# The other half's output products before the second head's queries and scores, and two batches of dots before its choice of places

### Which function is being tuned?

```python
h = h + merged @ w_out[l]                                   # "output products"
h = h + memory_cross_attention(rms_norm(h, norm_cross[l]), ...)
h = h + peer_ffn(rms_norm(h, norm_ffn[l]), ...)
...
q = (xt @ w_q).reshape(T, H, 2, PEER_DKEY // 2)              # "queries"
s = jnp.einsum('thcd,hcnd->thcn', q, sub_keys)               # "scores"
top_s, top_i = lax.top_k(s, K)                               # K = 16
cand = (top_s[:, :, 0, :, None] + top_s[:, :, 1, None, :]).reshape(T, H, K * K)
best_s, best_j = lax.top_k(cand, K)                          # "choice of places"
expert = jnp.take_along_axis(cand_i, best_j, axis=-1)
g = jax.nn.softmax(best_s, axis=-1)
act = jax.nn.gelu(jnp.einsum('cd,chkd->chk', xc, u_tab[ec])) # "dots"
out = jnp.einsum('chk,chkd->cd', gc * act, v_tab[ec])        # "row products"
```

### What does the change do?

On TensorE, r01 and r11 now stand before the fourth set of queries (q00c) and before the scores of the second head (key00b). These two become a piece of the chain behind batch 0, and with them their copies on ScalarE (qp00c, s00b). The other head's queries q10a move from before batch 0 to behind batch 1, and the next pieces up to the scores sc1 partly move one batch back. On VectorE the dots of batches 0 and 1 come before the second head's choice (select_first(1)), with the addition of r11's product (h11) between them; inside that choice batches 2 and 3 are now dotted. ScalarE's exponential for the second head moves from batch 2 to batch 4.

```diff
-                                   "pt0", "pv0", "w00", "w10", "tp0", "a11", "q00a", "key00a", "q00b", "tx1", "q00c", "r01", "key00b", "r11"])
+                                   "pt0", "pv0", "w00", "w10", "tp0", "a11", "q00a", "key00a", "tx1", "q00b", "r01", "r11", "q00c", "key00b"])
...
-                                     "qp00a", "s00a", "qp00b", "x1", "qp00c", "s00b", "exp00"])
+                                     "qp00a", "s00a", "x1", "qp00b", "exp00", "qp00c", "s00b"])
...
-        CHAIN_PE = {-1: "q10a", 1: "q10b", 2: "key10", 3: "tz1", 5: "cq1a", 6: "cq1b", 8: "sc1", 9: "q20a", ...
+        CHAIN_PE = {0: "key00b", 1: "q10a", 2: "q10b", 3: "key10", 4: "tz1", 6: "cq1a", 7: "cq1b", 8: "sc1", 9: "q20a", ...
...
-        CHAIN_ACT = {2: "qp10", 3: "s10", 5: "z1", 8: "cqt1", ...
+        CHAIN_ACT = {0: "s00b", 3: "qp10", 4: "s10", 6: "z1", 8: "cqt1", ...
...
             keys_pe(pe, 0, 5, (0, 1)).then_inc(*l_pe.up("key00a"))
-            heads_pe(pe, "pq0", 0, 3, (2,), range(2, 8)).then_inc(*l_pe.up("q00b"))
             pe.wait_ge(*l_dve.at("sx11"))
             turn_half_pe(pe, SGA[:, 1, :], (6, 7), l_pe.up("tx1"))
-            pe.wait_ge(*l_act.at("qp00b"))
-            heads_pe(pe, "pq0", 0, 3, (3,)).then_inc(*l_pe.up("q00c"))
+            heads_pe(pe, "pq0", 0, 3, (2,), range(2, 8)).then_inc(*l_pe.up("q00b"))
             pe.wait_ge(*l_act.at("x1"))
             out_pe(pe, "o20", 1, 1).then_inc(*l_pe.up("r01"))
-            pe.wait_ge(*l_act.at("qp00c"))
-            keys_pe(pe, 0, 0, (2, 3)).then_inc(*l_pe.up("key00b"))
             out_pe(pe, "o21", 1, 2).then_inc(*l_pe.up("r11"))
...
         def chain_pe(pe, name):
-            if name == "tz1":
+            if name == "key00b":
+                pe.wait_ge(*l_act.at("qp00b"))
+                heads_pe(pe, "pq0", 0, 3, (3,)).then_inc(*l_pe.up("q00c"))
+                pe.wait_ge(*l_act.at("qp00c"))
+                keys_pe(pe, 0, 0, (2, 3)).then_inc(*l_pe.up("key00b"))
+            elif name == "tz1":
...
         def peer_pe(pe):
             pe.wait_ge(*l_dve.at("id64"))
-            chain_pe(pe, CHAIN_PE[-1])
+            pe.wait_ge(*l_act.at("s00a"))
...
         def chain_act(act, name):
-            if name == "z1":
+            if name == "s00b":
+                act.wait_ge(*l_pe.at("q00c"))
+                queries_evac(act, 3, (3,)).then_inc(*l_act.up("qp00c"))
+                act.wait_ge(*l_pe.at("key00b"))
+                keys_evac(act, 0, 0, 0, (2, 3)).then_inc(*l_act.up("s00b"))
+            elif name == "z1":
...
             for b in range(len(SIZES)):
-                if b == 2:
+                if b == 4:
                     exp_first_act(act, 1, p_act)
...
             added(dve, 1, 0, 1).then_inc(*l_dve.up("h10"))
             gates_first(dve, 0)
+            dots(dve)
+            dve.wait_ge(*l_pe.at("r11"))
+            added(dve, 1, 1, 2).then_inc(*l_dve.up("h11"))
+            dots(dve)
             select_first(dve, 1)
             shifted_first(dve, 1)
-            dve.wait_ge(*l_pe.at("r11"))
-            added(dve, 1, 1, 2).then_inc(*l_dve.up("h11"))
             gates_first(dve, 1)
```

More of the change, by code:

```diff
@@ L1852, in program @@
                                      "h10", "h11"])
-        CHAIN_PE = {-1: "q10a", 1: "q10b", 2: "key10", 3: "tz1", 5: "cq1a", 6: "cq1b", 8: "sc1", 9: "q20a", 10: "q20b", 12: "key20", 13: "pt1",
+        CHAIN_PE = {0: "key00b", 1: "q10a", 2: "q10b", 3: "key10", 4: "tz1", 6: "cq1a", 7: "cq1b", 8: "sc1", 9: "q20a", 10: "q20b", 12: "key20", 13: "pt1",
                     15: "pv1", 17: "w1a", 18: "w1b", 21: "tp1", 22: "q30a", 23: "q30b", 25: "key30", 26: "q01a", 27: "q01b", 29: "key01",
                     30: "q11a", 31: "q11b", 33: "key11", 34: "q21a", 35: "q21b", 37: "key21", 38: "q31a", 39: "q31b", 41: "key31"}
-        CHAIN_ACT = {2: "qp10", 3: "s10", 5: "z1", 8: "cqt1", 11: "soft1", 12: "qp20", 13: "s20", 15: "cpt1", 17: "ot1", 23: "p1", 25: "qp30",
+        CHAIN_ACT = {0: "s00b", 3: "qp10", 4: "s10", 6: "z1", 8: "cqt1", 11: "soft1", 12: "qp20", 13: "s20", 15: "cpt1", 17: "ot1", 23: "p1", 25: "qp30",
                      26: "s30", 29: "qp01", 30: "s01", 33: "qp11", 34: "s11", 37: "qp21", 38: "s21", 41: "qp31", 42: "s31"}
         CHAIN_DVE = {7: "meanc1", 11: "neg1", 13: "soft1", 21: "w1", 25: "means1"}
-        k_pe, k_act = Steps(sem("k_pe"), CHAIN_PE.values()), Steps(sem("k_act"), CHAIN_ACT.values())
+        k_pe = Steps(sem("k_pe"), [n for n in CHAIN_PE.values() if n != "key00b"])
+        k_act = Steps(sem("k_act"), [n for n in CHAIN_ACT.values() if n != "s00b"])
         k_dve = Steps(sem("k_dve"), CHAIN_DVE.values())
@@ L2116, in halves_act @@
             keys_evac(act, 0, 0, 5, (0, 1)).then_inc(*l_act.up("s00a"))
+            act.wait_ge(*l_pe.at("tx1"))
+            chunks_evac(act, 1, (6, 7), None, range(8)).then_inc(*l_act.up("x1"))
             act.wait_ge(*l_pe.at("q00b"))
             queries_evac(act, 3, (2,)).then_inc(*l_act.up("qp00b"))
[L2119 to L2124, removed]
             exp_first_act(act, 0, l_act)
```

### What does the profiler show before the change?

How to read it: one execution, slowest core, us unless ns; L and a number is a source line. 1 busy time by engine, 2 the same in 40 slices (tenths; PEclk the granted TensorE clock), 3 DMA queues, 4 the chain that set the end, 5 groups by cost and what they waited for, 6 DMA issues and landing times.

```text
span 1507.2 us, 21231 instructions
## 1 busy us (share of the span) xinstructions
PE 1253.1 (83%) x8497; PEld 742.3 (49%) x8497; DVE 761.7 (51%) x1804; ACT 476.1 (32%) x1246; POOL 277.7 (18%) x294
## 2 busy tenths in 40 slices
PE   8999999999799999999999976878765655565556
PEld 7787555656456557977766634345311111111112
DVE  5744222212112115567852876677576665767444
ACT  5933010111001016356742344332323232323223
POOL 0000000000000001101000333344433343333331
PEclk9999999999899999999999999899877777768878
DMA  9548999999999999544451799999999999999996
GB/s 393 205 178 350 429 422 427 424 426 424 424 425 425 425 425 388 196 169 142 163 240 56 282 424 420 421 410 420 421 421 421 420 422 421 421 422 421 421 421 276
DMA packets 65016, 544.11 MB, mean 361 GB/s; under 512 B 6672, under 2 KB 7184, under 8 KB 13200
## 3 DMA queue, kind: packets, MB, share of 16 engines
q1 hardware_dynamic: 26592, 273.85, 44.3%
q0 software_dynamic: 38016, 268.45, 43.1%
q10 hardware_dynamic: 304, 0.39, 0.1%
HBM read 541.62 MB, written 1.05 MB: 360 GB/s over the span
## 4 chain that ended last, share of the span: by engine, by line
PE 48%; DMA 33%; issue 6%; DVE 5%; ACT 5%; POOL 2%; POOLq 0%; ACTq 0%; DVEq 0%; SPq 0%
PE PS L205 47%; DMA AR<-in_uv,CO 26%; DMA AR<-in_w_up 4%; PE PS L215 2%; DMA XN<-in_uv,CO 2%; DVE AR L2461 1%; DMA EX<-in_w_up 1%; POOL AR L2712 1%; DVE LO L201 1%; ACT HI L194 1%; ACT Wk L2356 1%; ACT SM L2350 0%; POOL AR L2684 0%; POOL AR L2709 0%; DMA CO<-in_const 0%
## 5 line engine op out<-in xcount | busy, mean ns | idle before, releaser
L205 PE MATMUL PS<-AR,Wk 64*64 64x512 f32 (+3 forms) x2040 | 371.3, 735 | 164.6 <-ACT Wk L2356 151.0
L2461 DVE CUSTOM_DVE_ANT_0 AR<-AR,PS 128x1024 f32<-128x1024 f32 x193 | 234.8, 1220 | 164.3 <-DMA AR<-in_uv,CO 158.1
L205 PEld LDWEIGHTS PS<-AR,Wk 64*64 64x64 f32 (+3 forms) x2040 | 100.3, 160 | 390.4 <-ACT Wk L2356 253.0
L2712 POOL DMA_INDIRECT AR<-in_uv,CO x186 | 179.0, 963 | 275.7 <-PE PS L205 240.3
L205 PE MATMUL PS<-AR 128*64 128x256 f32 (+3 forms) x1656 | 193.9, 386 | 8.9 <-issue 4.3
L205 PEld LDWEIGHTS PS<-AR 128*64 128x64 f32 (+3 forms) x1656 | 121.8, 140 | 86.2 <-issue 29.0
L319 POOL TENSOR_TENSOR ST<-ST 128x2 f32<-128x2 f32 (+3 forms) x14 | 13.1, 934 | 775.3 <-DVE ST L1183 480.5
L2346 ACT ACTIVATE RW<-SM 128x2 f32<-128x2 f32 (+1 forms) x132 | 26.9, 204 | 408.4 <-DVE SM L2461 394.4
L201 DVE TENSOR_TENSOR LO<-AR,HI 128x1024 fp32r<-128x1024 f32 x84 | 100.9, 1241 | 38.7 <-ACT HI L194 38.5
L1059 DVE TENSOR_TENSOR AR<-AR,PS 128x256 f32<-128x256 f32 x32 | 13.5, 421 | 191.9 <-ACT AR L910 191.9
L205 PE MATMUL PS<-Wk,AR 128*128 128x128 f32 (+2 forms) x816 | 96.5, 311 | 2.5 <-issue 1.4
(11 more groups left out here) (342 smaller groups left out, 1867.4 us busy)
## 6 DMA issues: line engine op xcount, KB each, us to landing
AR<-in_w_up SPq DMA_DIRECT2D x24, 2048.0 KB, 14.7
AR<-in_w_down SPq DMA_DIRECT2D x24, 2048.0 KB, 14.7
AR<-in_w_gate SPq DMA_DIRECT2D x24, 2048.0 KB, 14.7
AR<-in_w_in SPq DMA_DIRECT2D x13, 2048.0 KB, 10.0
EX<-in_w_gate SPq DMA_DIRECT2D x4, 2048.0 KB, 14.8
Wk<-in_w_up SPq DMA_DIRECT2D x4, 2048.0 KB, 14.7
EX<-in_w_down SPq DMA_DIRECT2D x4, 2048.0 KB, 14.7
Wk<-in_w_gate SPq DMA_DIRECT2D x4, 2048.0 KB, 15.0
```

Source lines behind the costliest of these rows:

```text
L205: return pe.matmul(o, l, r, start=start, stop=stop, skip_group_check=True)
L2461: t = dve.tensor_tensor_reduce(r, r, P(6 if g < 128 else 2, 2), 1.0, 0.0, ALU.mult, ALU.add, DT[:, g:g + 1])
L2712: pool.indirect_dma_start(RING[k], None, uv, bass.IndirectOffsetOnAxis(ap=IDX[:, g:g + 1], axis=0)).then_inc(g_in[k], 16)
```

### What were the times without the change?

| | |
|---|---|
| time, median of 3 runs | 1509.84 us (1508.76 to 1511.33) |
| the profiled execution's own time | 1509.06 us |
| its span | 1507.2 us |
| PE busy | 1253.1 us (83%) |
| DVE busy | 761.7 us (51%) |
| ACT busy | 476.1 us (32%) |
| POOL busy | 277.7 us (18%) |
| DMA moved | 544.11 MB, 361 GB/s in the mean |
| of it by the gathers (software queue) | 268.45 MB |

### What was expected?

Gathers of 256 table rows at 420 GB/s were taken to bound the kernel from 866 to 1480 us. Terms of -2.1 and +0.5 us gave about -1.5 us, so 1508.3 us, range 1505.5 to 1511.5 us.

### What happened to the run time?

Change in run time: +0.44%.

| | before | after |
|---|---|---|
| time, median of 6 runs | 1509.83 us (1508.76 to 1511.33) | 1516.53 us (1514.56 to 1517.27) |
| ratio after / before, 95% interval | | 1.0044 [1.0034, 1.0055] |
| span of the profiled execution | 1507.2 us | 1515.0 us |
| first gather issued | 838.83 us | 840.88 us |
| last gather issued | 1481.49 us | 1489.41 us |

The change makes the kernel 6.7 us slower. The medians were 6.7 us apart, so about 0.8 us of them lie outside the 5.87.

What follows compares the result with a forecast made beforehand.

Steps and rivals of the forecast that it cites:

- What bounds the kernel: From 866 to 1480 us, gathers of 256 table rows at 420 GB/s for 614 us; only DMA loss at their start is winnable.
- The early steps: Around 847 to 860 us: second output product about 1.6 us earlier, first dots 3.5 us, first refill about 5 us.
- VectorE's waits for r11 and for the second head's scores: Behind the first batch's row products: about 2 us for the second product, about 3 us for scores; second choice ends near 872.
- The step that failed: While gathers live on what is queued, the queue runs nearly, not wholly, empty; some 0.5 us of the gain goes.
- The prediction's own rival: Before the ring grows, two waits, 5 us together, drain seven places; DMA idles some 5 us; 1513.5 us; chance of slower 0.13.
- The gain: From 850 to 866 us, earlier gathers and refills close most of the 2.1 us the DMA loses against 420 GB/s.

### Why was the prediction wrong?

About 1508.3 us were forecast, in a range of 1505.5 to 1511.5 us; 1516.53 us were measured, 6.7 us more than before. The main cause: VectorE, whose dots decide when places in the ring of gathered rows come free, is made to wait for two sets of scores that the change moves behind row products. With the second head's scores put back ahead of the row products, 2.97 us of the 5.87 us lost between the first and the last gather's issue came back; with the next head's queries and scores, and the pieces behind them, put back at their old batches, 2.87 us; with both, 5.68 us, and the kernel took 1510.22 us against 1509.63 us before.

**What bounds the kernel (right).** It was said that 614 us of gathers at 420 GB/s bound the kernel and that only DMA time lost at the start counts. From 906 us on both kernels run at 420 GB/s, and the loss is a hole ahead of that: 315 GB/s from 882 to 906 us, 6.0 us at 420 GB/s.

**The early steps (right).** The second half's second output product (r11) about 1.6 us earlier, the first dots 3.5 us earlier and the first refill about 5 us earlier were forecast. Counted from the first gather's issue they measured 1.8, 3.9 and 4.8 us.

**VectorE's waits for r11 and for the second head's scores (right in size).** About 2 and about 3 us were forecast; 1.91 and 2.88 us were measured.

**The step that failed.** The prediction took VectorE's wait of 1.26 us for a gather at 888.23 us as a sign that VectorE "was not far behind", let the queue of gathers run "nearly, not wholly, empty", and charged 0.5 us. By the DMA's rates, with stretches counted from the first gather's issue, this term was 6.8 us: 5.9 us in the 24 us of the hole (320 GB/s against 423) and 0.9 us around it. The two waits that the prediction named make 4.8 us, and the kernel before had a reserve of 4.1 us to set against them: VectorE's three waits for gathers between 866 and 873 us, 1.78, 1.10 and 1.25 us. What it left out are two waits further on. The next head's scores come one batch later by the same table, and VectorE stood 2.03 us for them. The second head's exponential is asked for right behind the subtraction that feeds it, where before the addition of r11's product stood in between, and VectorE stood 1.50 us. Together that is 8.3 us, and with 1.6 us for the fourth gather, which VectorE now comes to before it has landed, 9.9 us against 4.1. The difference is what was measured: the dots of batch 5 came 5.7 us late, for the same 33 us of work of VectorE. The 18th gather came 6.6 us late, and with seven places the DMA ran empty: a share of 0.70 from 890 to 898 us. The prediction's own rival, that the waits drain the places before the ring grows, is what happened. It was priced at 1513.5 us, 3.0 us short: it too counted two of the four waits, and about 0.8 us of the 6.7 lie outside the time between the gathers.

**The gain (right in size, and outweighed).** 2.1 us were to be won from 850 to 866 us. Counted from the first gather's issue, the changed kernel won 2.0 us there, at 418 GB/s against 365. With both sets of scores put back 1.9 us were won, at 414 GB/s, and 1.5 us of them lost again from 882 to 906 us, at 394 GB/s. With VectorE's new order alone, and TensorE's as before, the first refill did not come earlier, and the kernel took 1510.96 us, a ratio of 1.0013 [1.0004, 1.0023]. In the four variants of the changed kernel (one set of scores put back, the other, both, and both with r11's addition later) the first refill came 2.5 or 4.8 us earlier, and none was faster than the kernel before beyond the noise. The reading that fits is that between 866 and 906 us VectorE has its choices and dots to do at any rate, and places filled earlier at 857 us only reach it sooner than it can use them. With both sets of scores put back VectorE was busy 15.65 of the 16 us from 882 to 898 us, in which the DMA fell to 390 and 368 GB/s; taking r11's wait away as well (1509.36 us) changed nothing that can be measured. This reading was argued from the waits and busy times and not isolated.

**A mechanism on the way.** The exponential needs another table of ScalarE than the weights around it. In the changed kernel a load of 1.28 us precedes it, and another of 1.28 us follows at 877.29:

```profile
875.76 1.28 ACT L2359 ACT_TABLE_LOAD   x1
877.05 0.22 ACT L2359 ACTIVATE RW<-RW 128x16 f32<-128x16 f32 x1
```

In the kernel before, ScalarE had nothing to do at this point and loaded at 859.99 us, ahead of the subtraction; after the change the copy of the next head's queries (875.14 us) stands in front of it, and the load makes up most of VectorE's 1.50 us. The Trainium skill, page "ScalarE: Activation LUTs", section "What ACT_TABLE_LOAD costs", gives about 1283 ns for one load; the trace agrees, with 1.28 us. It adds a drain of about 1380 ns to every switch; here the exponential starts 0.01 us after the load's end, and the load 0.02 us after the end of the copy ahead of it, so no such time shows on either side.

### What carries over to other kernels?

A queue that is full at 420 GB/s says nothing of the engine that empties it: before moving work behind that engine's back, add up its idle time in the stretch (here 4.1 us of waits for gathers) and every wait that the new order makes, also those one table entry further on. Where one order list is shifted by a piece, all that stands behind it shifts too; read the list to the point where the ring grows, not to the edited line. Work that frees a buffer early may be worth nothing if the next consumer of that buffer is already the slower one, as the variants here suggest. And compare two profiles by stretches counted from the same event: counted from the span's start, a shift of 2 us made a gain of 2.0 us look like 0.6.

### What did the runs show of the hardware?

The first gather was issued at 838.83 us before and at 840.88 us after. The order of instructions first differs some 3 us ahead of it, and by then the delay had long been there: one and the same ScalarE instruction started at 679.96 us before and at 681.98 us after. 1.44 us of this arise between 672 and 680 us, in TensorE's stretch of the second block's first stage. That stretch before, after, and with both sets of scores put back:

```profile
668.00:680.00 12.00, 11.88 (x78) 9.37 (x78) 8.55 (x22) 5.23 (x15) 0.00 (x0) 0.86 0.12 22
668.00:680.00 12.00, 12.00 (x70) 9.10 (x70) 7.30 (x19) 4.58 (x12) 0.00 (x0) 0.74 0.01 2
668.00:680.00 12.00, 11.89 (x84) 9.18 (x83) 8.67 (x23) 5.85 (x15) 0.00 (x0) 1.00 0.20 52
```

TensorE's granted clock was 0.86, 0.74 and 1.00 in the mean; 1.00 is 2.4 GHz, and the others are mixes of 2.4 and 1.2 GHz. TensorE was busy in nearly all of the stretch in all three. The time between the same two ScalarE instructions, at 672 and at 680 us, follows the clock in all seven profiled executions: 7.23 us in the two at 1.00, 7.85 us in the three at 0.86, and 9.25 and 9.29 us in the two at 0.72 and 0.74. The code up to there is the same in all seven. The first gather, issued between 838.66 and 840.88 us, also carries differences from ahead of 672 us (0.6 us in the changed kernel, 1.4 us with VectorE's new order alone), which were not followed up. Whether the order of later code can change the clock this early, or whether it differs from one execution to the next of the same kernel, was not tried: each kernel was profiled once. It is why the time between the gathers, and not the span, is compared above.
